# Expert-job loops with a fixed count of eight and a second loop for the rest, in a two-layer flow backbone on one core

## The diff under test

Every engine's loop over a count from the register is split in two: a loop over the constant eight, and behind it a loop over the number of further jobs, read from `JOBI[NJ]`, which now holds that number alone. In the loop of eight, SyncE takes the expert from the loop's counter and no longer reads the list; the last of the eight jobs is written out of the loop, as the expert after it comes from the list. The waits on `jobs_ready` and the reads of the number move behind the first loop, on TensorE without a wait of its own. The list's first eight entries are zeroed and no longer filled. The bodies of both loops are the same functions, so each engine's program holds the job's code twice.

```diff
@@ -518,15 +518,18 @@
                     sp.wait_ge(wo_psum[1], 4)
                 load("exp", m, a["w_exp"][0, m])
             job(0, 0, 1, RING)
+            with sp.Fori(1, NE - 1) as j:
+                job(j, j, j + 1)
             sp.wait_ge(jobs_ready, 1)
 
             def listed(j):
 
-                return sp.value_load(JOBI[0:1, bass.ds(j, 1)], min_val=0, max_val=NE - 1)
-
-            jobs = sp.value_load(JOBI[0:1, NJ:NJ + 1], min_val=NE, max_val=NE + NOVER)
-            with sp.Fori(1, jobs) as j:
-                job(j, listed(j), listed(j + 1))
+                return sp.value_load(JOBI[0:1, j], min_val=0, max_val=NE - 1)
+
+            job(NE - 1, NE - 1, listed(slice(NE, NE + 1)))
+            over = sp.value_load(JOBI[0:1, NJ:NJ + 1], min_val=0, max_val=NOVER)
+            with sp.Fori(0, over) as j:
+                job(j + NE, listed(bass.ds(j + NE, 1)), listed(bass.ds(j + NE + 1, 1)))
             for b in range(4):
                 sp.wait_ge(x_ready, 4 * 3 + b + 1)
                 sp.dma_start(a["out_x"][:, 2 * b:2 * b + 2], XT[:, 2 * b:2 * b + 2]).then_inc(y_out, 16)
@@ -1062,11 +1065,12 @@
             pe.wait_ge(down_free, 1)
             modulation(1, 10, MOD_TILES)
             pe.wait_ge(mod_ready, 6)
-            pe.wait_ge(jobs_ready, 1)
-            jobs = pe.value_load(JOBI[0:1, NJ:NJ + 1], min_val=NE, max_val=NE + NOVER)
             turn_tokens(0)
-            with pe.Fori(0, jobs) as j:
+            with pe.Fori(0, NE) as j:
                 swiglu("exp", NS * j + NS, j, 1)
+            over = pe.value_load(JOBI[0:1, NJ:NJ + 1], min_val=0, max_val=NOVER)
+            with pe.Fori(0, over) as j:
+                swiglu("exp", NS * (j + NE) + NS, j + NE, 1)
             turn_outputs(1)
 
 
@@ -1379,11 +1383,13 @@
 
             for u in range(AHEAD):
                 split("exp", u)
+            tokens_high(0)
+            with act.Fori(0, NE) as j:
+                job(j)
             act.wait_ge(jobs_ready, 1)
-            jobs = act.value_load(JOBI[0:1, NJ:NJ + 1], min_val=NE, max_val=NE + NOVER)
-            tokens_high(0)
-            with act.Fori(0, jobs) as j:
-                job(j)
+            over = act.value_load(JOBI[0:1, NJ:NJ + 1], min_val=0, max_val=NOVER)
+            with act.Fori(0, over) as j:
+                job(j + NE)
             for g in range(G):
                 act.wait_ge(pick_full[2 * g], 16)
                 fn(PICK[g][:, 0], PICK[g][:, 0], ACT.Copy, scale=SHARE[:, g, 0:1]).then_inc(pick_act, 1)
@@ -1510,11 +1516,13 @@
                                                  None).then_inc(rows_in, 16)
             pool.wait_ge(rows_in, 16 * 2 * G)
             tokens_in(0)
+            with pool.Fori(0, NE) as j:
+                job(j)
             pool.wait_ge(jobs_ready, 1)
-            jobs = pool.value_load(JOBI[0:1, NJ:NJ + 1], min_val=NE, max_val=NE + NOVER)
-            with pool.Fori(0, jobs) as j:
-                job(j)
-            pool.wait_ge(y_free, 16 * jobs + 32)
+            over = pool.value_load(JOBI[0:1, NJ:NJ + 1], min_val=0, max_val=NOVER)
+            with pool.Fori(0, over) as j:
+                job(j + NE)
+            pool.wait_ge(y_free, 16 * over + 16 * (NE + 2))
             tt(ZERO[:, 0:1], ZERO[:, 0:1], ZERO[:, 0:1], ALU.add).then_inc(zero_ready, 1)
             pool.wait_ge(zero_ready, 2)
             for g in range(G):
@@ -1914,8 +1922,7 @@
             order(tt(oh2, ra, wide(R2[3]), ALU.is_equal))
             tt(chs, oh1, oh2, ALU.add).then_inc(chosen, 1)
             nc.vector.memset(WARM, 0.0)
-            nc.vector.memset(JOBE[:, NE:], 0.0)
-            order(nc.vector.tensor_copy(JOBE[:, 0:NE], con("expert")))
+            order(nc.vector.memset(JOBE, 0.0))
             dve.wait_ge(place_psum, 1)
 
 
@@ -1940,7 +1947,7 @@
                 order(tt(CNT[:, 3], CNT[:, 3], con("expert"), ALU.mult))
                 order(nc.vector.reduce_sum(JOBE[:, NE + k:NE + k + 1], CNT[:, 3], AX))
             nc.vector.tensor_copy(JOBI[:, 0:NJ], JOBE)
-            ts(JOBI[:, NJ:NJ + 1], CNT[:, 1, NE - 1:NE], float(NE), None, ALU.add).then_inc(jobs_ready, 1)
+            nc.vector.tensor_copy(JOBI[:, NJ:NJ + 1], CNT[:, 1, NE - 1:NE]).then_inc(jobs_ready, 1)
 
             dve.wait_ge(second_exp, 1)
             order(ts(R2[2], R2[1], 1.0, None, ALU.add))
@@ -1964,11 +1971,12 @@
 
             for u in range(AHEAD):
                 split("exp", u)
-            dve.wait_ge(jobs_ready, 1)
-            jobs = dve.value_load(JOBI[0:1, NJ:NJ + 1], min_val=NE, max_val=NE + NOVER)
             tokens_low(0)
-            with dve.Fori(0, jobs) as j:
+            with dve.Fori(0, NE) as j:
                 job(j)
+            over = dve.value_load(JOBI[0:1, NJ:NJ + 1], min_val=0, max_val=NOVER)
+            with dve.Fori(0, over) as j:
+                job(j + NE)
 
             for g in range(G):
                 dve.wait_ge(pick_full[2 * g + 1], 16)
```

## What the kernel has to compute

```python
D_MODEL, N_EXPERTS, TOP_K, D_FF_EXPERT = 1024, 8, 2, 2816

def swiglu(x, wg, wu, wd):
    return (jax.nn.silu(x @ wg) * (x @ wu)) @ wd

def top2_moe_swiglu(x, router_w, router_b, exp_wg, exp_wu, exp_wd):
    xt = x.reshape(B * T, D)
    probs = jax.nn.softmax((xt @ router_w) + router_b, axis=-1)
    top_p, top_i = lax.top_k(probs, TOP_K)
    top_p = top_p / jnp.sum(top_p, axis=-1, keepdims=True)
    combine = jnp.sum(jax.nn.one_hot(top_i, N_EXPERTS) * top_p[..., None], axis=1)
    out = jnp.zeros_like(xt)
    for e in range(N_EXPERTS):
        out = out + combine[:, e:e + 1] * swiglu(xt, exp_wg[e], exp_wu[e], exp_wd[e])
    return out.reshape(B, T, D)
```

## Where the time went without the edit

| what | value |
|---|---|
| median of 3 runs | 1746.15 us (1743.97 to 1748.09) |
| the profiled execution's own time | 1746.15 us |
| span of the profiled execution | 1744.5 us |
| busy in the span | TensorE 92%, weight load 74%, VectorE 66%, ScalarE 52%, GpSimd 9% |
| mean DMA traffic | 246 GB/s |
| w_exp loads | 265 of 1024 KB, median 7.2 us from issue to landing |

### Profiler output for the unedited kernel

The page is one execution under the profiler, slowest core; times in us unless marked ns, Lnnn a source line. Parts: engine busy times, 40 slices in busy tenths (PEclk is TensorE's granted clock), DMA queues, the critical chain, the costliest instruction groups (busy, mean ns, idle before and its releaser), DMA issues.

```text
span 1744.5 us, 30098 instructions
## 1 busy us (share of the span) xinstructions
PE 1605.1 (92%) x10614; PEld 1284.0 (74%) x10614; DVE 1153.0 (66%) x1709; ACT 904.6 (52%) x1265; POOL 153.2 (9%) x237
## 2 busy tenths in 40 slices
PE   5899999998779999899877999999999999999994
PEld 2667777776658888699755877878787878878783
DVE  3436666667245555322034989989898989889895
ACT  1232222231124444233123888788787878888884
POOL 0033333333000000011001000000000000000001
PEclk9899999999989999899876999999999999999997
DMA  9631111007475544533373999999999999999972
GB/s 397 264 139 53 42 40 45 39 13 264 190 308 177 189 145 181 217 137 137 124 313 143 372 358 380 373 367 372 364 373 366 377 362 377 369 373 365 371 287 85
DMA packets 62287, 429.60 MB, mean 246 GB/s; under 512 B 6912, under 2 KB 8064, under 8 KB 15232
## 3 DMA queue, kind: packets, MB, share of 16 engines
q1 hardware_dynamic: 54432, 403.20, 60.7%
q0 software_dynamic: 6192, 22.55, 3.5%
q10 hardware_dynamic: 1584, 2.73, 0.4%
HBM read 411.15 MB, written 17.30 MB: 246 GB/s over the span
## 4 chain that ended last, share of the span: by engine, by line
PE 78%; DVE 11%; DMA 4%; ACT 3%; issue 2%; POOL 1%; DVEq 0%; ACTq 0%; POOLq 0%; SPq 0%
PE PS L881 33%; PE PS L911 17%; PE PS L631 5%; PE PS L608 3%; PE PS L979 3%; DMA MIX<-w_mod 2%; DVE LO L1542 2%; PE PS L984 2%; PE PS L588 2%; PE PS L898 1%; PE PS L572 1%; DVE MIX L1684 1%; PE PS L714 1%; PE PS L694 1%; PE PS L704 1%
## 5 line engine op out<-in xcount | busy, mean ns | idle before, releaser
L1542 DVE TENSOR_TENSOR LO<-W,HI 128x1024 fp32r<-128x1024 f32 x596 | 704.8, 1220 | 126.5 <-ACT HI L1092 84.7
L1092 ACT ACTIVATE HI<-W 128x1024 fp32r<-128x1024 f32 x596 | 618.2, 1058 | 109.1 <-PE PS L881 57.0
L881 PE MATMUL PS<-HI,XHI 128*128 128x512 f32 x880 | 356.3, 405 | 22.0 <-ACT XHI L1288 11.2
L881 PE MATMUL PS<-HI,XLO 128*128 128x512 f32 x880 | 346.5, 394 | 0.0
L881 PE MATMUL PS<-LO,XHI 128*128 128x512 f32 x880 | 266.8, 393 | 1.4 <-DVE LO L1542 0.3
L881 PEld LDWEIGHTS PS<-HI,XHI 128*128 128x128 f32 x880 | 166.4, 189 | 60.6 <-issue 14.6
L881 PEld LDWEIGHTS PS<-LO,XHI 128*128 128x128 f32 x880 | 164.8, 189 | 43.5 <-DVE LO L1542 8.0
L881 PEld LDWEIGHTS PS<-HI,XLO 128*128 128x128 f32 x880 | 166.9, 190 | 31.8
L911 PE MATMUL PS<-HI,HHI 128*128 128x512 f32 x440 | 172.3, 392 | 0.0
L911 PE MATMUL PS<-HI,HLO 128*128 128x512 f32 x440 | 171.4, 390 | 0.0
L911 PE MATMUL PS<-LO,HHI 128*128 128x512 f32 x440 | 132.1, 390 | 0.0
(11 more groups left out here) (296 smaller groups left out, 1968.5 us busy)
## 6 DMA issues: line engine op xcount, KB each, us to landing
W<-w_exp SPq DMA_DIRECT2D x265, 1024.0 KB, 7.2
W<-w_ffn SPq DMA_DIRECT2D x33, 1024.0 KB, 4.9
MIX<-w_mod SPq DMA_DIRECT2D x28, 1024.0 KB, 12.3
W<-w_mod SPq DMA_DIRECT2D x20, 1024.0 KB, 11.9
W<-w_rkv SPq DMA_DIRECT2D x8, 1792.0 KB, 7.2
W<-w_qkv SPq DMA_DIRECT2D x8, 1536.0 KB, 7.8
x_rows<-ZERO POOLq DMA_DIRECT2D x1, 6144.0 KB, 24.0
HTB<-x_rows POOLq DMA_DIRECT2D x9, 512.0 KB, 9.6
```

The source lines that it names most:

```text
L881: last = mm(PS[2 * (s % 2) + g], x[:, 2 * n + k, T * g:T * g + T], w[:, 512 * k:512 * k + 512], start=(n == 0 and k == 0 and i == 0 and le ...
L1092: fn(HI[:, u % NBUF], raw_unit(phase, u), ACT.Copy).then_inc(hi_ready, 1)
L1542: tt(LO[:, u % NBUF], raw_unit(phase, u), HI[:, u % NBUF].bitcast(F32), ALU.subtract)\
```

## A guess before measuring

The prediction took TensorE to bound the kernel where the change acts. It summed -0.5 us at the start, 0 for eight jobs and 0 to +1 us at the end to 1746.2 us, no change, between 1741 and 1751.5 us.

## Timing with the edit

The edit cost 5.5% of the run time.

The changed kernel takes 1842.97 us (median of 4 runs, 1841.24 to 1848.67) against 1747.12 us (1743.97 to 1750.18) for the kernel before in the same comparison. The ratio is 1.0554, with a 95% interval of 1.0523 to 1.0586: slower by 5.5%, some 96 us. (A ratio here is worked out from the single runs and differs a little from the quotient of the two medians.) The profiled execution has a span of 1845.9 us, 101.4 us more than the one of before.

What follows compares the result with a forecast made beforehand.

Steps and rivals of the forecast that it cites:

- branches over a second copy of the body: Behind the last job: every engine reads the second count and branches past the unused second body, 0 to +1 us.
- the rival named for a slower end: At eight seams: engines wait for instructions, half a microsecond each, giving 1750 us; chance of slower 0.18.
- the jobs themselves: In the eight jobs: TensorE bounds, nobody waits for weight loads, so removing SyncE's list reads gains 0 us.
- the start: Ahead of job 0: the moved wait and count read were hidden behind the token-row fetch; gain at most 0.5 us.
- The end: Behind the last job: GpSimd's read, multiplication and short branch fit into its 2.46 us store wait; 0 to +1 us.

## Review

### Why the prediction was wrong

The routing of these inputs needs eight jobs and no further one, so the second loop should have run zero times, and ran once: nine stores of output rows instead of eight, 298 weight loads of 1 MB instead of 265, and 95.26 us from the eighth store to the ninth. A stored count of one gave the same nine jobs and 1843.29 us, against 1842.97 us for the count of zero. With a test around the second loop, and all else of the change left in, the kernel took 1750.11 us, a ratio of 0.9996 (0.9978 to 1.0014) to the kernel before. And the kernel before with one more job in its single loop took 1850.28 us, a ratio of 1.0571 (1.0533 to 1.0608), within the noise as large as the change's 1.0554. The output stays right, since the extra job reads rows of zeros and writes rows that no token gathers; that is why nothing but the time and the counts shows it.

**The step that failed.** The prediction said that behind the last job every engine reads the second count and "branches over a second copy of the body", at 0 to +1 us. No such branch is in the trace; the only comparison of that loop stands behind its body. The step took the meaning of the loop, zero times for a count of zero, for granted. Its sum was then -0.5 + 0 + 1 at most; the missing term was +95.3 us. The kernel that the prediction had in mind, with a branch over the second body, is the one with the test, and that one did measure no change. The profile before held what was needed to price it: a job is 96.35 us from store to store, and 265 = 8 x 33 + 1 loads say that the new count is zero. It couldn't show the behaviour itself, as no loop there is entered with nothing to do: the count there was eight, and SyncE's loop from 1 to 8 runs seven times. The range of 1741 to 1751.5 us was drawn around costs of microseconds, and the rival named for a slower end, half a microsecond of waiting for code at each seam between jobs, was of the wrong kind: the seams took no longer.

**What held: the jobs themselves.** The prediction said that neither the constant count nor SyncE without its reads of the list would shorten a job, since TensorE lacks work only where ScalarE and VectorE split the next job's first weights. Jobs 1 to 7 took 674.42 us before, 674.49 us in the changed kernel and 674.47 us in a kernel with only the loop of eight. TensorE's idle time where two jobs meet stayed near 3 us (21.4 us at seven such seams before, 23.4 us at eight after).

**What held: the start.** The wait for `jobs_ready` and the read of the count, taken out of the entry into the first job, were hidden behind the fetch of the token rows. The chain at the start of job 0 has the same steps after: the fetch, the turns on TensorE (1.98 us before, 1.95 after), and the two splits (0.60 and 0.69 in both). The fetch was 3.50 us before and 5.76 us after. In the changed kernel with the count made one larger, which has the same code there, it was 3.63 us, and in the one with the test 5.75 us; so this is taken as scatter. From the start of the fetch to the first store of output rows it took 107.19 us before, 107.26 us in the kernel with only the loop of eight and 107.04 us in the one with the count made one larger, both with the new start and a fetch of 3.6 us: no gain, where 0.5 us at most had been allowed.

**The end.** GpSimd's read of the count was said to fit into the time in which its last store lands. With the second loop under its test, where the branch does exist, it did: the branch was over at 1723.4 us, and the store landed at 1727.3 us. But that store took 4.78 us to land, where before it had taken 2.93 us, and GpSimd idled 4.32 us instead of 2.46 us. So in that trace the end cost 1.9 us more and not 0 to 1, by a slower store. Five packets of fetched instructions that the kernel before doesn't have travelled there, and the store's last two packets of 4 KB moved only when the last of the five ended, at 1726.04 us. That they kept it back is likely and not shown, and the time of the whole kernel doesn't resolve it. In the changed kernel the tail was even 2.3 us shorter than before, by an accident of the same fault: the wait for the stores is computed from the count of zero, so the store of the empty job isn't waited for. With the count made one larger that wait came back, 3.01 us from the issue of the last store to the next instruction instead of 0.56 us.

The Trainium skill's page "Runtime: NRT & Kernel Launch", section "Instruction fetch mechanics", says that a taken branch whose target is outside the window already held makes the engine fetch code by DMA before it goes on. In the kernel with the test, five more instruction packets travel on two queues around the branch than in the kernel before. But a stall of GpSimd can't be seen there, as it waited until 1727.3 us for its store, and the last instruction packet had ended at 1726.04 us.

### What to carry to other kernels

Before a loop's count may become zero, find out what the loop does with zero, and count the passes in the trace: instructions of one kind that happen once a pass (here stores and weight loads) show an extra pass where a right output can't. When a difference in time is close to one pass of a loop (96 against 96.35 us), look at the counts before any theory of clocks, queues or code. Splitting a rare remainder into a second loop can pay only if the common case is guarded, and here even the form with the test gained nothing, because the reads that it moved had been off the path all along.

### What the runs showed that was not expected

The ninth job of the changed kernel is 95.26 us long and the seven before it 96.35 us each. In the first loop each pass opens with a table load of ScalarE of 1.283 us at the seam, on the chain that sets the time, even when the pass before ended with the same function's table; in the second loop's only pass there is none. In the first loop the two ways to its head bring different tables, the exponential's from the code ahead and Silu's from the pass before. In the second loop both ways bring Silu's. ScalarE's loop over the attention heads fits this: it is entered with the exponential's table and ends with it, and its line for the exponential has one load, at 746.5 us, for 32 uses. That this is why the load is left out there is argued from the code and wasn't tried; nor was a kernel with the load moved ahead of the first loop, whose gain, if each of the seven seams gives the 1.09 us by which the ninth job was shorter, would be an estimated 7.6 us (7 x 1.09).

The Trainium skill's page "ScalarE: Activation LUTs", section "What ACT_TABLE_LOAD costs", has about 1283 ns for the load, the same for every table set, and all loads here measure 1283 ns. For a switch to a different set it adds about 1380 ns of draining, 2.66 us in all. At the seams no such switch takes place, as Silu's table is loaded over itself, and 1.09 us was saved by the one job without the load. Behind the jobs ScalarE does switch, to the square root. In the chain that ended last, before (start us, us, what):

```profile
1732.53 1.15 ACT B L1392 x2
1733.68 0.02 issue
1733.70 1.28 ACT L1395
1734.98 0.01 issue
1734.99 0.30 ACT NROOT L1395
```

From the end of the instruction ahead of the load to the start of the one behind it there are 1.31 us, so the trace doesn't show the draining, and here the measurement decides.
